# Row-grouped sums, four x buffers, tables one step later, norm and projection in parts, and a 512-column matmul ahead of each half of the attention's scores

**Profiler page.** The page is one execution under the profiler, slowest core; times in us unless marked ns, Lnnn a source line. Parts: engine busy times, 40 slices in busy tenths (PEclk is TensorE's granted clock), DMA queues, the critical chain, the costliest instruction groups (busy, mean ns, idle before and its releaser), DMA issues.

```text
span 1665.3 us, 20897 instructions; the slowest of 8 cores (1651.7 to 1665.3 us)
## 1 busy us (share of the span) xinstructions
PE 1215.8 (73%) x7648; PEld 641.1 (38%) x7648; DVE 993.0 (60%) x1453; ACT 637.5 (38%) x1053; POOL 97.6 (6%) x175
## 2 busy tenths in 40 slices
PE   0332398839777896799779938945877788999994
PEld 0121285424433442344334417523443444444441
DVE  5897917865545553688885732985555554225555
ACT  2344423345555533133222452344546443222222
POOL 3100010110000003000000000000000000000000
PEclk9855589959986557799898969977998655999997
DMA  9773299392100001445356859311120200229214
GB/s 169 114 139 106 68 206 151 48 137 43 18 13 20 20 4 29 55 88 123 72 90 153 212 121 164 70 13 58 23 32 20 45 16 1 32 45 236 30 51 151
DMA packets 171124, 132.68 MB, mean 80 GB/s; under 512 B 52432, under 2 KB 145168, under 8 KB 170768
## 3 DMA queue, kind: packets, MB, share of 16 engines
q0 software_dynamic: 86560, 41.00, 21.3%
q1 hardware_dynamic: 84464, 90.34, 21.2%
HBM read 132.76 MB, written 39.55 MB: 103 GB/s over the span
## 4 chain that ended last, share of the span: by engine, by line
PE 58%; DVE 20%; ACT 10%; issue 6%; DMA 4%; POOL 0%; SPq 0%; DVEq 0%; ACTq 0%; POOLq 0%
PE ps L1660 11%; PE ps L1146 7%; PE ps L1662 5%; PE ps L1720 5%; PE ps L997 4%; PE ps L1285 4%; PE ps L1536 3%; PE ps L1535 3%; PE ps L1278 3%; DMA xt<-x 2%; ACT hT L713 2%; PE ps L1225 2%; DVE p L823 2%; PE ps L695 2%; PE ps L1052 1%
## 5 line engine op out<-in xcount | busy, mean ns | idle before, releaser
L1660 PE MATMUL ps<-hT,wbf 128*128 128x512 bf16 x1024 | 260.3, 400 | 25.9 <-DMA wbf<-w_in 10.8
L1675 ACT ACTIVATE sg<-ps 128x512 f32<-128x512 f32 x128 | 76.3, 597 | 280.9 <-PE ps L1662 270.6
L1660 PEld LDWEIGHTS ps<-hT,wbf 128*128 128x128 bf16 x1024 | 101.7, 102 | 163.8 <-issue 60.7
L1720 PE MATMUL ps<-mg,wbf 128*128 128x512 bf16 x512 | 113.5, 383 | 6.9 <-DVE mg L1694 4.7
L1146 PE MATMUL ps<-hT,wbf 128*128 128x512 bf16 x512 | 111.0, 379 | 1.4 <-issue 1.4
L1689 DVE TENSOR_TENSOR mg<-sg,ps 128x512 bf16<-128x512 f32 x64 | 43.8, 686 | 108.4 <-ACT sg L1675 107.3
L457 POOL DMA_DIRECT2D wbf<-w_in x42 | 37.1, 885 | 897.3 <-PE ps L1662 363.7
L944 PE MATMUL ps<-GTc,bbb 64*16 64x240 bf16 x256 | 47.2, 348 | 56.3 <-DVE GTc L825 46.2
L1693 DVE TENSOR_TENSOR tAb<-sg,ps 128x512 f32<-128x512 f32 x64 | 43.9, 686 | 64.4 <-ACT sg L1675 62.9
L1720 PEld LDWEIGHTS ps<-mg,wbf 128*128 128x128 bf16 x512 | 50.2, 99 | 69.5 <-issue 11.0
L1535 PE MATMUL ps<-Pm,VT 128*128 128x128 bf16 x256 | 74.2, 290 | 3.7 <-DVE Pm L1590 3.7
(11 more groups left out here) (226 smaller groups left out, 2166.9 us busy)
## 6 DMA issues: line engine op xcount, KB each, us to landing
wbf<-w_in POOLq DMA_DIRECT2D x32, 512.0 KB, 9.2
wbf<-w_mod POOLq DMA_DIRECT2D x24, 512.0 KB, 20.0
xt<-x SPq DMA_DIRECT2D x4, 2048.0 KB, 18.3
tb_gt<-GTc SPq DMA_DIRECT2D x16, 512.0 KB, 3.3
tb_bt<-stg SPq DMA_DIRECT2D x32, 256.0 KB, 3.3
Bt<-tb_bt SPq DMA_DIRECT2D x2, 4096.0 KB, 17.7
GT<-tb_gt SPq DMA_DIRECT2D x16, 512.0 KB, 5.6
xo<-x SPq DMA_DIRECT2D x4, 2048.0 KB, 20.1
```

The source lines that it names most:

```text
L1660: pe.i.matmul(b1[:], wm[:, kt, oc2 * 128:(oc2 + 1) * 128], hTs(kt, tt * 512, 512), start=(kt == 0), stop=(kt == 7))
L1675: s_ma.inc(act.i.activation(SG[q % 2][:], PS[(q % 2) * 2][:], AF.Sigmoid), l, part, b, oc2, tt)
L1720: mm = pe.i.matmul(PS[q % 6][:], wv[oc // 2][:, kt, (oc % 2) * 128:(oc % 2 + 1) * 128], mg[:, kt * T + tt * 512: kt * T + (tt + 1) * 512], ...
```

**Timings so far.**

| | us |
|---|---|
| Median of three runs (1665.56 to 1666.5) | 1666.12 |
| Profiled execution | 1666.35 |
| Its span, slowest core (5) | 1665.3 |
| Spans of all cores | 1651.7 to 1665.3 |
| Front, to the start of u of layer 0 | 0 to 216.17 |
| of it DVE from its first tile of x | from 35 |
| Attention's scores and sums, layer 0 | 525.5 to 628.1 |
| Merge with the tables of layer 1 | 628.5 to 896.85 |
| Output product and norm of layer 1 | 896.85 to 993.81 |
| Attention of layer 1 begins | 1303.8 |
| Last addition and last norm | 1639.98 to 1665.3 |

**Computes.**

```python
h = rmsnorm(x, norm_g) * (1 + scale) + shift      # scale, shift, gate = silu(cond) @ w_mod + b_mod
u, gate_a, q, k, v, gate_b, g_low, m_a, m_b = split(h @ w_in)
y_a = s5_branch(u) * silu(gate_a)                 # bidirectional diagonal state space, gelu, glu
y_b = gla_branch(q, k, v, g_low) * silu(gate_b)   # below
merged = sigmoid(m_a) * (y_a @ w_pa) + sigmoid(m_b) * (y_b @ w_pb)
x = x + gate * (merged @ w_o)
```

```python
o = (scores(q, k, decay) masked) @ v + (q * exp(b)) @ S_start
o = rmsnorm(o) over the head's channels, times gla_norm_g
```

**Patch.** Eight edits, in the order of the program:

1. x has four buffers instead of two, and all four loads are issued at the start. The order of the front is new: pieces of tables stand between the position additions and the norms, and the modulation products follow the fourth norm. The scratch of the position embedding moves into the tables' space.
2. The first norm's output is written in two halves, as is that of layer 1, so that ACT can begin with the first four channel groups.
3. In the tables of both layers, ACT, PE and SP have one more yield ahead of block (0, 0): each of their blocks comes one step later against DVE's.
4. In attention, PE executes ahead of each half of the scores one 512-column matmul (hT times a matrix of ones) into the bank that the scores then overwrite.
5. The sums of an item are grouped: the eight products of 64 partitions first, then the eight of 128.
6. In layers' ends, the squares are made in four parts, each as soon as two channel groups of xo are done, and PE's sum starts with the first part.
7. The last norm signals after every two channel groups.
8. y is stored in four parts of 512 KB per token tile.

The diff, cut to its core:

```diff
@@ -164,13 +164,10 @@
 
 
     r = Region(PH)
-    XT = [r("xt%d" % i, 8 * 512, F32) for i in range(2)]
+    XT = [r("xt%d" % i, 8 * 512, F32) for i in range(NTT)]
     sq0 = r("sq0", 8 * 512, BF16)
     rstd0 = r("rstd0", 512, F32)
     rstmp0 = r("rstmp0", 512, F32)
-    pang = r("pang", 4 * NP, F32)
-    pt1 = r("pt1", 4 * NP, F32)
...
@@ -646,13 +647,15 @@
         s_xo[tt].inc(sp.i.dma_start(out=V(XO[tt], 4096, 0, [[512, 8], [1, 512]]), in_=src), l, tt)
 
     def sp_xos(l, tt):
-        last = l == DEPTH - 1
-        if last:
-            sp.wait_ge(s_nx, l + 1, tt)
-        else:
+        if l < DEPTH - 1:
             sp.wait_ge(s_wov, l, tt, 7)
-        dst = V(y_d if last else xs_d, 8 * T, tt * 512, [[T, 8], [1, 512]])
-        s_xos[tt].inc(sp.i.dma_start(out=dst, in_=V(XO[tt], 4096, 0, [[512, 8], [1, 512]])), l, tt)
+            dst = V(xs_d, 8 * T, tt * 512, [[T, 8], [1, 512]])
+            s_xos[tt].inc(sp.i.dma_start(out=dst, in_=V(XO[tt], 4096, 0, [[512, 8], [1, 512]])), l, tt)
+            return
+        for h in range(4):
+            sp.wait_ge(s_nx, l + 1, tt, h)
+            dst = V(y_d, 8 * T, h * 2 * T + tt * 512, [[T, 2], [1, 512]])
+            s_xos[tt].inc(sp.i.dma_start(out=dst, in_=V(XO[tt], 4096, h * 1024, [[512, 2], [1, 512]])), l, tt, h)
 
 
     def pe_mod(l, b):
@@ -686,12 +689,19 @@
         s_mod.inc(dve.on(dve.i.tensor_tensor(modv[:, 16:24], src[:, 16:24], vecs[l][:, 16:24], ALU.add), s_mod_mm, l, 11), l, "gate")
 
 
-    def act_norm_sq(l, tt, xt, sq):
-        s_nsq.inc(act.i.activation(sq[:], xt[:], AF.Square), l, tt)
+    NSQ = [1, 4, 4]
+    NNX = [2, 2, 4]
+
+    def act_norm_sq(l, tt, xt, sq, st=None, *key):
+        w = 4096 // NSQ[l]
+        for h in range(NSQ[l]):
+            if st is not None:
+                act.wait_ge(st, *key, (h + 1) * 8 // NSQ[l] - 1)
+            s_nsq.inc(act.i.activation(sq[:, h * w:(h + 1) * w], xt[:, h * w:(h + 1) * w], AF.Square), l, tt, h)
 
     def pe_norm(l, tt, sq, bank):
-        pe.wait_ge(s_nsq, l, tt)
         for c in range(8):
+            pe.wait_ge(s_nsq, l, tt, c * NSQ[l] // 8)
             mm = pe.i.matmul(PS[bank][:], onesD[:], sq[:, c * 512:(c + 1) * 512], start=(c == 0), stop=(c == 7))
         s_nmm.inc(mm, l, tt)
 
@@ -699,23 +709,24 @@
         s_nrt.inc(act.on(act.i.activation(rs_tmp[:], PS[bank][:], AF.Ln, bias=eps_t[:, 0:1], scale=1.0), s_nmm, l, tt), l, tt)
         act.wait_ge(s_nrt, l, tt)
         if tt >= 1:
-            act.wait_ge(s_nx, l, tt - 1)
+            act.wait_ge(s_nx, l, tt - 1, NNX[l] - 1)
         s_nre.inc(act.i.activation(rstd[:], rs_tmp[:], AF.Exp, scale=-0.5), l, tt)
 
     def dve_norm(l, tt, xt, rstd, out):
-        s_nx.inc(dve.on(dve.i.tensor_tensor(V(out, 4096, 0, [[512, 8], [1, 512]]), V(xt, 4096, 0, [[512, 8], [1, 512]]),
-                                     V(rstd, 512, 0, [[0, 8], [1, 512]]), ALU.mult), s_nre, l, tt), l, tt)
+        for h in range(2):
+            s_nx.inc(dve.on(dve.i.tensor_tensor(V(out, 4096, h * 2048, [[512, 4], [1, 512]]), V(xt, 4096, h * 2048, [[512, 4], [1, 512]]),
+                                                V(rstd, 512, 0, [[0, 4], [1, 512]]), ALU.mult), s_nre, l, tt), l, tt, h)
 
     def act_norm_out(l, tt, xt):
-        act.wait_ge(s_nx, l, tt)
         act.wait_ge(s_mod, l, "gs")
         for c in range(8):
+            act.wait_ge(s_nx, l, tt, c // 4)
             ins = act.i.activation(hTs(c, tt * 512, 512), xt[:, c * 512:(c + 1) * 512], AF.Identity, bias=modv[:, c:c + 1], scale=gs[:, c:c + 1])
         s_hT.inc(ins, l, tt)
 
 
-    FRONT = [("x", 0), ("x", 1), ("S", 2), ("pm", 0), ("n", 0), ("n", 1), ("S", 4), ("mod", 0), ("h", 0), ("h", 1), ("S", 3), ("x", 2), ("x", 3), ("S", 1),
-             ("n", 2), ("n", 3), ("h", 2), ("h", 3), ("S", 20), ("gate", 0)]
+    FRONT = [("x", 0), ("S", 1), ("n", 0), ("x", 1), ("S", 1), ("n", 1), ("S", 1), ("x", 2), ("S", 1), ("n", 2), ("x", 3), ("S", 1), ("n", 3), ("pm", 0), ("mod", 0), ("S", 1), ("h", 0),
+             ("S", 1), ("h", 1), ("S", 1), ("h", 2), ("S", 1), ("h", 3), ("S", 20), ("gate", 0)]
 
     def act_pos():
         s_posa.inc(act.on(act.i.activation(freq[:], pidx[:, 0:2], AF.Exp, scale=-math.log(10000.0) / 256.0), s_const, "pidx"), "freq")
@@ -887,6 +898,8 @@
         yield
         for b in range(-1, 8):
             for i in range(2):
+                if (b, i) == (0, 0):
+                    yield
                 if b >= 0:
                     jq, d, n = b // 2, b % 2, b * 2 + i
                     act.wait_ge(s_tm, l, "Bt", b, i)
@@ -1493,6 +1510,8 @@
                     pe.wait_ge(s_lgv, l, 1, 1, 2 + i, "KE")
                 else:
                     pe.wait_ge(s_pm, l, 0, NI - 2 + i, half)
+
+                pe.i.matmul(PS[b][:], onesH[:], hTs(0, tt * 512, 512), start=True, stop=True)
                 for nl in range(2):
                     n = tt * 4 + half * 2 + nl
                     for d in range(2):
@@ -1526,14 +1545,17 @@
                 pe.wait_ge(s_lga, l, 1, 1, NTT - 1, "sp")
             else:
                 pe.wait_ge(s_kte, l, 1, NTT - 1)
+
+            for ni in range(4):
+                n = tt * 4 + ni
+                for d in range(2):
+                    pe.i.matmul(PS[b][:, ni * 128:(ni + 1) * 128], SH[c][d][h2 * 64:(h2 + 1) * 64, n * 128:(n + 1) * 128], QE[c][d][h2 * 64:(h2 + 1) * 64, n * 128:(n + 1) * 128], start=((ni, d) == (0, 0)), stop=False)
             for ni in range(4):
                 n = tt * 4 + ni
                 pe.wait_ge(s_pm, l, c, i, ni // 2)
-                out = PS[b][:, ni * 128:(ni + 1) * 128]
                 for d in range(2):
                     pc = ((ni % 2) * 2 + d) * 128
-                    pe.i.matmul(out, VT[c][:, n * 256 + h2 * 128: n * 256 + (h2 + 1) * 128], PM[(i * 2 + ni // 2) % 4][:, pc:pc + 128], start=(d == 0), stop=False)
-                    mm = pe.i.matmul(out, SH[c][d][h2 * 64:(h2 + 1) * 64, n * 128:(n + 1) * 128], QE[c][d][h2 * 64:(h2 + 1) * 64, n * 128:(n + 1) * 128], start=False, stop=(d == 1))
+                    mm = pe.i.matmul(PS[b][:, ni * 128:(ni + 1) * 128], VT[c][:, n * 256 + h2 * 128: n * 256 + (h2 + 1) * 128], PM[(i * 2 + ni // 2) % 4][:, pc:pc + 128], start=False, stop=((ni, d) == (3, 1)))
             s_om.inc(mm, l, c, h2, tt)
 
         for d in range(2):
@@ -1748,16 +1770,16 @@
                     for c in range(8):
                         xs = XO[tt - 1][:, c * 512:(c + 1) * 512]
                         ins = dve.i.scalar_tensor_tensor(xs, xs, fng[:, c:c + 1], rstd1[:], ALU.mult, ALU.mult)
-                    s_nx.inc(ins, l + 1, tt - 1)
+                        if c % 2 == 1:
+                            s_nx.inc(ins, l + 1, tt - 1, c // 2)
 
     def act_wo(l):
         for tt in range(NTT):
-            act.wait_ge(s_wov, l, tt, 7)
             if tt >= 1:
                 act.wait_ge(s_nmm, l + 1, tt - 1)
             elif l == 0:
                 tables_end(act, 1)
-            act_norm_sq(l + 1, tt, XO[tt], sq1)
+            act_norm_sq(l + 1, tt, XO[tt], sq1, s_wov, l, tt)
             act_norm_rt(l + 1, tt, rstmp1, rstd1, 6 + tt % 2)
             if l < DEPTH - 1:
                 act_norm_out(l + 1, tt, XN)
@@ -1777,14 +1799,12 @@
 
     def prog_sp():
         sp_params()
-        sp_x(0)
-        sp_x(1)
+        for tt in range(NTT):
+            sp_x(tt)
         tab = sp_tables(0)
         step(tab, 3)
         for what, n in FRONT:
-            if what == "h" and n + 2 < NTT:
-                sp_x(n + 2)
-            elif what == "S":
+            if what == "S":
                 step(tab, n)
         drain(tab)
         for l in range(DEPTH):
```

29 lines of the change are left out of this document (16 added, 13 removed).

**Outcome.** Run time went down by 3.4%.

The changed kernel takes 1609.28 us in the median, against 1666.31 for the kernel before in the same session: the ratio is 0.9658 with an interval of 0.9639 to 0.9676, a gain of 57 us. Some executions of any version have a die whose cores run some per cent longer at a lower clock; the times and ratios here leave them out. The forecast was 1601.3, the range 1565 to 1627, and 1588 to 1616 for the case that was forecast.

The account below looks back on a forecast made before the run. Bounds by stretch: DVE in the front, a PE-DVE ring in layer 0's merge, PE in attention, four-engine chains at the ends. Front -8, merge -26, attention -16, output -8, tail -7: 1666.35 - 65 = 1601.3; range 1565 to 1627.

Parts of the forecast that it names:

- The ring of PE and DVE: Layer 0's merge: PE waits 17.2 for DVE's GTc, DVE 20.7 for ACT's sigmoids of PE's products; opening it is part of -26.
- DVE no longer waits: Layer 0's merge: with table blocks later, PE runs ahead and 20.6 of DVE's 20.7 of waiting goes.
- the step of 4.54: Attention's second half at half clock: a grouped step with two fillers takes 4.54, -0.3 seven times.
- only wait longer: Attention's first half: PE waits for DVE's state, so shorter PE work saves just 0.14 six times, -0.8.
- +14 for fillers and -22 for grouping: Attention, per layer: fillers alone cost 14 (32 x 0.43), grouping the sums alone saves 22.
- Rival B: Attention: fillers raise the clock in the second half, -14 a layer, 1573 in all, 1560 if the first half warms; 28%.
- C: Layer 0's merge: DVE waits for table buffers or stores delay xo loads, -26 becomes about -3, 1624 in all; 11%.
- D: Attention: fillers on the path and grouping saves only half, +8 a layer instead of -8, 1633 in all; 5%.
- Front, -8: Start of the kernel to 208: 18.5 of DVE waits replaced by 10.4, range -12 to -4.
- the 4.5 for the modulation blocks: Front: block 7 gets a buffer only when PE's products start, so DVE has the modulation 4.5 later.
- covered for all but the first, by about 1.5; uncovered it costs up to 3: Layer 0's output stage: loads of xo 1 to 3 land in time except the first, whose delay costs up to 3.
- issued some 9 later: Layer 0's output stage: loads of xo 1 to 3, behind the table stores, start some 9 later against the output products.

Follow-up runs that it names:

- e3: Changed kernel without the extra yield in the tables made in layer 0's merge, the front's lag kept: 1631.28 us, ratio 0.9780.
- e1: Changed kernel without the 64 filler matmuls in attention: 1581.94 us, ratio 0.9489.
- e2: Changed kernel with attention's sums of 128 and 64 partitions in turn again, fillers kept: 1659.47 us, ratio 0.9952.
- e7: Changed kernel with three fillers instead of one ahead of each half of the scores: 1625.28 us, ratio 0.9734.
- e11: Changed kernel without fillers, with the last table block and AA's store earlier and four modulation blocks ahead of norm 2: 1569.36 us, ratio 0.9397.
- e4: Changed kernel with the last table block behind merge product 60 and AA's store behind block 4: 1604.21 us, ratio 0.9620.
- e9: Changed kernel without fillers, last table block, AA's store and modulation blocks earlier, squares of the last two norms in one piece: ratio 0.9470, two executions.
- e10: Changed kernel without fillers, last table block, AA's store and modulation blocks earlier, y stored once per token tile: 1589.7 and 1591.8 us.
- e6: Changed kernel with the first four modulation blocks of PE moved from behind norm 3 to ahead of norm 1: 1610.99 us, ratio 0.9649.

**Why the prediction was right, and where it was not.**

**Merge, -26 forecast, -26.5 measured (mean).** The ring of PE and DVE was the bound and the lag opened it; e3 gives 26.5 for the lag alone. The step "DVE no longer waits" holds to the row. DVE is then the bound, as its 22.67 against PE's 18.5 said.

**Attention, -8 a layer forecast, -7.4 and -7.5 measured.** In the second half the working holds: the step of 4.54 is 4.52 in the trace. In the first half the number is right and the reason is not. The prediction has a shorter PE "only wait longer" there, -0.14 an item, and the item did go from 6.82 to 6.68. But without fillers it is 5.49 (e1), and with fillers and the old order 7.85 (e2): PE's time counts in that ring. Grouping takes 1.2 to 1.3 off an item, the fillers put 1.0 to 1.2 back, and the small difference is what was forecast, by luck. The split into +14 for fillers and -22 for grouping is 16.2 and 23.5 in the runs; 14 is 32 products of 0.43, and the 2.4 above it are changes between 64-row and 128-row products that the fillers add. Rival B, with 28%, didn't come. The Trainium skill ("TensorE: Matmul & The Clock Gate", "Why this matters for your kernels") says that a TensorE kept continuously busy gets its full clock; with 10.00 of 10 busy at 0.50 the trace disagrees here. e7 shows that the mechanism of B exists with three fillers, so 28% was not absurd, but at that dose it doesn't pay.

Of the other rivals, C's first half (DVE waiting for a table buffer) doesn't appear in the changed kernel, and its second half, the loads of xo delayed, is what the output stage below lost; the chance of 11% was for a much larger loss. D, grouping that saves only half, is excluded by e2.

**Front, -8 forecast, -4.3 measured in the mean and -4.5 on core 1.** The working of the new front was right nearly everywhere: waits 10.0 for 10.1, u at 208.5 for 208. What failed is the other end of the difference. It was taken from core 5, whose front had 216.2 and a wait of 7.8 for x; the mean was 212.0. The front's length before differs from core to core (208.5 to 216.2), and a saving read off the slowest core is too large for the others. e11 shows that the 4.5 for the modulation blocks, found in the prediction's sum, was a real 2.9 that could be had.

**Output stage of layer 0, -8 forecast, -4.1 measured, -1.8 on core 1.** The gain itself is right: without the late load it is 88.6 (e3) or 88.1 (e4), that is -8.3 and -8.8. The step that failed is "covered for all but the first, by about 1.5; uncovered it costs up to 3", behind loads "issued some 9 later". Before, on core 5, xo 1 was issued at 891.08, 5.8 ahead of the output products; 9 later is 3.2 behind them. It was 8.5 behind on core 1, 14.3 later and not 9. Here is SP on core 5 before (timeline; the rows after are in the chain above):

```profile
888.34 0.39 SPq L964 DMA_DIRECT2D tb_a<-AA  x1
891.08 6.71 SPq L646 DMA_DIRECT2D xo<-x  x3
```

The later table block was in the working, and it moved the issue of AA's store as forecast: from 8.5 ahead of the output products (888.34) to 0.2 ahead (854.39). The landing of that store, for which the loads wait, was not in it: it took 2.5 before and 8.5 on core 1 now, 8.5 to 11.2 over the cores. POOL's timeline, core 5 before and core 1 after, has a likely reason:

```profile
895.46 1.76 POOL L457 DMA_DIRECT2D wbf<-w_in  x2 [30.61 <-PE ps L1662]
```

```profile
852.26 1.76 POOL L460 DMA_DIRECT2D wbf<-w_in  x2 [25.40 <-PE ps L1684]
```

Before, the two weight loads of 512 KB came 7.1 behind the store; now they are 2.1 ahead of it. No run moves them alone, so this is not shown. With the load's 16.3 on top (the first of the three took 15.3 before) xo 1 is there 24.9 after the output products begin; it was needed at 16.3, and the wait is 8.6 instead of up to 3. The sum itself charged nothing for it. By the 20.1 that the prediction quotes for a landing, even its own 9 would have left xo 1 some 7 late (3.2 + 20.1 - 16.4), which it did not add up.

**Tail, -7 forecast, -7.6 measured (mean).** The squares give 2.4 (7.33 to 4.88) and 2.7 by e9, 2.1 forecast; the stores give 5.2 in the mean from DVE's end (12.2 to 7.0) and some 5.7 on four cores of e10, 5 forecast.

**The sum.** -65 was forecast and core 5, the one that it was worked out on, has -65.0, in good part by chance: it came out 4.4 short in the output stage and 3.0 in the tail, and had 4.1 more between u and attention, where nothing was changed, 3.5 in the merge and 2.0 in the front. The kernel's time is the slowest core's, and that is another core after the change; which one, differs between executions. The mean over the cores fell by 57.1, near the 57.0 of the kernel, and that is what the sum should have aimed at. Against it the -65 is 7.9 too much: 3.7 of that in the front, 3.9 in the output stage of layer 0.

**What to carry to other kernels.**

Where two engines wait for each other in a ring, look for the one block that is consumed in the step in which it is made, and consume it a step later; but follow what is moved with it, down to the last store that a load behind it waits for. On half clock, count the changes between tiles of different height: they can cost as much as the products. Make a sum of stages on the mean core, and then ask which core will be the slowest.

**What the runs showed of the hardware.**

- Products of 128 columns in 64-row and 128-row tiles stood 0.22 us apart in turn and 0.107 in groups, at half clock, so a change cost about 0.115. Going from 16 changes an item to 4 took attention from 103.0 to 79.4 (e1).
- PE 10.00 of 10 us busy for two windows in a row at a granted clock of 0.50; with two more 512-column products ahead of each half of the scores it rose to 1.00 (e7), and an item took 3.47, as long as one at 0.50 without any filler (3.46, e1).
- A store of 128 KB that landed in 2.5 us took 8.5 with two weight loads of 512 KB issued 2.1 ahead of it, and the modulation weights, 512 KB a block, behind 8 MB of x made PE wait 8.18 and 10.77 (e6).
- Four stores of 512 KB in place of one of 2048 KB land in 3.0 each (median), where the whole took 7.2 before and 12.0 in e10; the end of the kernel came 7.0 after DVE's end in the mean instead of 12.2.
